# Per-layer unit counts for an expert loop, and six modulations of a two-layer MoE trunk placed elsewhere

### What is the reference?

```python
mod = jnp.dot(jax.nn.silu(c), w_mod) + b_mod          # 6144 columns per layer, for c and c_ctx
sh1, sc1, g1, sh2, sc2, g2 = jnp.split(mod[:, None, :], 6, axis=-1)
h = modulate(rms_norm(x, norm1_g), sh1, sc1)
p = split_columns(jnp.dot(h, w_in))                   # four mixers: retention, GQA, HGRN2, differential
x = x + g1 * jnp.dot(jnp.concatenate([o_ret, o_gqa, o_hg, o_df], axis=-1), w_out)
h2 = modulate(rms_norm(x, norm2_g), sh2, sc2).reshape(b * t, d)
y = routed_moe(h2, ...)                               # 32 experts, top 2 of one group, FF 512
x = x + g2 * y.reshape(b, t, d)
```

### What does the change do?

The counters `landed`, `used` and `spare_landed` exist once per layer, so unused turns do nothing. ScalarE no longer waits for the stores of y; GpSimd does. 14 of the 20 later mods stay in layer 0's dense stage, in other slots. Three (`MOD_LAST`) go into layer 0's dispatch: one behind the sums of squares, two behind the transposes of h2. Three (`MOD_AFTER`) go behind layer 0's last expert, ahead of the transposes of y. The branches of the diff for items 3 to 5 of `MOD_AFTER` have nothing to do, as that list has three items. In layer 0 expert 1 (spare buffers) is now loaded first and expert 0 (ring) after it, since the ring holds the weights of `MOD_LAST`. Several counters of other steps are merged across layers.

```diff
+MOD_AFTER = MOD_LATER[17:]
+MOD_SIDE, MOD_LAST = MOD_LATER[:14], MOD_LATER[14:17]
...
-        mods = [4, 5, 10, 11, 17, 18, 23] + [GQA_SLOT + x for x in (0, 4, 6, 8, 10, 12, 14, 16)] + [df + x for x in (0, 1, 3, 5, 6)]
+        mods = [4, 5, 11, 17, 18] + [GQA_SLOT + x for x in (0, 6, 8, 12, 15)] + [df + x for x in (0, 2, 4, 6)]
...
+LAST_MODS = {
+    "out": [("mod", 0)], "ss2b": [("modT", 0)], "h2t": [("mod", 1), ("mod", 2)], "pos": [("modT", 1), ("modT", 2)]}
+AFTER_MODS = {
+    "experts": [("mod", 0), ("mod", 1), ("modT", 0), ("mod", 2), ("modT", 1), ("modT", 2)],
...
@@ SyncE
+                    load_dense(sp, L, 0, RING, n)
                     sp.wait_ge(sem("y_all_gathered"), 1)
-                load_dense(sp, L, RING if L == 0 else 0, 2 * len(DENSE[L]))
+                load_dense(sp, L, RING, 2 * len(DENSE[L]))
...
-                load_expert(0, 0, None)
+                if L:
+                    load_expert(0, 0, None)
                 sp.wait_ge(sem("mix_read"), L + 1)
                 load_expert(1, 1, None)
+                if L == 0:
+                    load_expert(0, 0, None)
...
-                        with sp.Else():
-                            for i in range(6):
-                                if odd:
-                                    sp.wait_ge(spare_landed[i], (pair + spare_loads[L]) * 16)
-                                    sp.sem_inc(spare_landed[i], 16)
-                                else:
-                                    sp.wait_ge(landed[i], (pair + ring_loads[L]) * 16)
-                                    sp.sem_inc(landed[i], 16)
@@ TensorE
+                modulate_columns(last_mods(L, "out"))
                 spread((L, "ss2b"), (L, "ss2"), 1, lo)
+                modulate_columns(last_mods(L, "ss2b"))
...
+                modulate_columns(last_mods(L, "h2t"))
                 ps = begin(L, "pos")
...
+                modulate_columns(last_mods(L, "pos"))
                 ps = begin(L, "idx")
...
-                    for odd in range(2):
-                        with pe.If(pair * 2 + odd < n):
-                            experts_block(pair, odd)
-                        with pe.Else():
-                            for i in range(6):
-                                pe.wait_ge(used[i], pair * 2 + (odd + base))
-                                pe.sem_inc(used[i], 1)
+                    with pe.If(pair * 2 < n):
+                        experts_block(pair, 0)
+                        with pe.If(pair * 2 + 1 < n):
+                            experts_block(pair, 1)
+                if L == 0:
+                    pe.wait_ge(sem("y_read", L), n + 1)
+                    modulate_columns(mods_after("experts"))
@@ ScalarE
-                act.wait_ge(sem("y_stored", L, 0), ((n + 1) >> 1) * 32 + 32)
-                act.wait_ge(sem("y_stored", L, 1), (n >> 1) * 32 + 32)
-                act.sem_inc(sem("y_all"), 1)
+                if L == 0:
+                    for lu in MOD_AFTER[:3]:
+                        mod_copy(*lu)
@@ GpSimd
-                pool.wait_ge(sem("y_all"), L * PER_LAYER["y_all"] + 1)
+                pool.wait_ge(sem("y_stored", L, 0), ((n + 1) >> 1) * 32 + 32)
+                pool.wait_ge(sem("y_stored", L, 1), (n >> 1) * 32 + 32)
+                pool.sem_inc(sem("gather_turn"), 1)
@@ VectorE
+                if L == 0:
+                    for lu in MOD_AFTER[:3]:
+                        mod_add(*lu)
                 weigh(0)
                 weigh(1)
```

More of the change, by code:

```diff
@@ L76 @@
     qk_arg=18, qk_exp=18, dec=16, dec_free=8, mix_read=1, x_mixed=8,
-    mask=1, idx=1, table=1, scores=1, scores_T=1, y_all=1,
+    mask=1, idx=1, table=1, scores=1, scores_T=1,
     x_done=8, one_hots=1, normed=6)
@@ L160, in side_items @@
         slots[GQA_SLOT + 3 + x].append(("osb", x))
-    for slot, lu in zip(mods, MOD_LATER):
+    assert L or len(mods) == len(MOD_SIDE)
+    for slot, lu in zip(mods, MOD_SIDE):
         slots[slot].append(("mod", *lu))
@@ L170, in dense_order @@
 def dense_order(L):
-    order = [("mod", 0, u) for u in range(MOD_FIRST)] if L == 0 else []
+    order = [("mod", *lu) for lu in ([(0, u) for u in range(MOD_FIRST)] if L == 0 else MOD_AFTER)]
     items = PROJ_FIRST + PROJ_LEAD + [item for slot in side_items(L) for item in slot]
@@ L178, in dense_order @@
             order.append(item)
-    return order + [("out", L, i) for i in range(2)]
+    order += [("out", L, i) for i in range(2)]
+    return order + ([("mod", *lu) for lu in MOD_LAST] if L == 0 else [])
 DENSE = [dense_order(L) for L in range(LAYERS)]
@@ L198, in softmax_pair, with pairs_ahead, norm_number @@
     return n // len(tts), tts[n % len(tts)]
+def pairs_ahead(L):
+    return sum(HEADS * len(token_tiles(x)) for x in range(L))
+def norm_number(name, L):
+    return 2 * L + (name == "ss2")
 def side_jobs(L, slot):
@@ L228, in softmax_jobs, with last_mods, mods_after, mod_jobs @@
     return jobs
+LAST_MODS = {
+    "out": [("mod", 0)], "ss2b": [("modT", 0)], "h2t": [("mod", 1), ("mod", 2)], "pos": [("modT", 1), ("modT", 2)]}
+AFTER_MODS = {
+    "experts": [("mod", 0), ("mod", 1), ("modT", 0), ("mod", 2), ("modT", 1), ("modT", 2)],
+    "ss1": [("mod", 3)], "ss1b": [("modT", 3), ("mod", 4), ("mod", 5)],
+    "first": [("modT", 4)], "second": [("modT", 5)]}
+def last_mods(L, stage):
+    return [(what, *MOD_LAST[n]) for what, n in LAST_MODS[stage]] if L == 0 else []
+def mods_after(stage):
+    return [(what, *MOD_AFTER[n]) for what, n in AFTER_MODS[stage] if n < len(MOD_AFTER)]
+def mod_jobs(items):
+    return [(lm, what, u) for what, lm, u in items]
 def plan_jobs():
@@ L236, in plan_jobs @@
         if L:
-            jobs.append((L, "ss1"))
+            jobs += [(L, "ss1")] + mod_jobs(mods_after("ss1"))
         if L == 0:
@@ L241, in plan_jobs @@
         else:
-            jobs.append((L, "ss1b"))
-        jobs += [(L, *x) for x in PROJ_FIRST + PROJ_LEAD]
+            jobs += [(L, "ss1b")] + mod_jobs(mods_after("ss1b"))
+        for n, x in enumerate(PROJ_FIRST + PROJ_LEAD):
+            jobs.append((L, *x))
+            if L and n < 2:
+                jobs += mod_jobs(mods_after(("first", "second")[n]))
         for m in range(LEVEL_STEPS):
@@ L260, in plan_jobs @@
             jobs += [(L, "h2t", i, half) for half in range(2)]
-        jobs += [(L, "pos"), (L, "idx")]
+        jobs += mod_jobs(last_mods(L, "h2t")) + [(L, "pos")] + mod_jobs(last_mods(L, "pos")) + [(L, "idx")]
+        if L == 0:
+            jobs += mod_jobs(mods_after("experts"))
         for g in segs:
@@ L439, in build_program, with layer_of @@
         first_unit = {what: unit0[L] + 2 * n for L in range(LAYERS) for n, what in enumerate(DENSE[L])}
[L440 to L445, removed]
+        landed_in = [[sem("landed", L, i) for i in range(RING)] for L in range(LAYERS)]
+        used_in = [[sem("used", L, i) for i in range(RING)] for L in range(LAYERS)]
+        spare_landed_in = [[sem("spare_landed", L, i) for i in range(6)] for L in range(LAYERS)]
+        ring_loads = [2 * len(DENSE[L]) // RING for L in range(LAYERS)]
+        def layer_of(n):
+            return sum(1 for x in unit0[1:LAYERS] if n >= x)
         full = [sem("bank_full", i) for i in range(8)]
@@ L485, in down_unit, with load_dense @@
             return ring[:, i, :, :].rearrange("p a n -> p (a n)").rearrange("p (k n) -> p k n", k=2)
-        def load_dense(sp, L, n0, n1):
+        def load_dense(sp, L, n0, n1, blocks=None):
             for m in range(n0, n1):
@@ L494, in load_dense @@
                     release_unit(sp, n - RING)
-                elif n >= RING:
-                    sp.wait_ge(used[n % RING], n // RING + spare_loads[L])
-                sp.dma_start(unit(n), src).then_inc(landed[n % RING], 16)
+                elif L:
+                    sp.wait_ge(used_in[L - 1][n % RING], blocks + ring_loads[L - 1])
+                sp.dma_start(unit(n), src).then_inc(landed_in[L][n % RING], 16)
         last_reader = {}
@@ L513, in release_unit @@
             wait_full(sp, last_reader[n])
-            sp.sem_inc(used[n % RING], 1)
+            sp.sem_inc(used_in[layer_of(n)][n % RING], 1)
         block = ctx.enter_context(nc.Block())
@@ L528, in _ @@
             load_dense(sp, 0, 0, RING)
+            n = None
             for L in range(LAYERS):
+                landed, used, spare_landed = landed_in[L], used_in[L], spare_landed_in[L]
                 if L:
+                    load_dense(sp, L, 0, RING, n)
                     sp.wait_ge(sem("y_all_gathered"), 1)
-                load_dense(sp, L, RING if L == 0 else 0, 2 * len(DENSE[L]))
+                load_dense(sp, L, RING, 2 * len(DENSE[L]))
                 dense_end = unit0[L] + 2 * len(DENSE[L])
                 d = dram[L]
-                base = ring_loads[L] + spare_loads[L]
+                base = ring_loads[L]
                 def load_expert(e, odd, used_before):
@@ L593, in arrived @@
             def arrived(n):
```

(68 more changed lines are left out.)

20 lines of the change are left out of this document (10 added, 10 removed).

### What did one profiled run look like?

The page is one execution under the profiler, slowest core; times in us unless marked ns, Lnnn a source line. Parts: engine busy times, 40 slices in busy tenths (PEclk is TensorE's granted clock), DMA queues, the critical chain, the costliest instruction groups (busy, mean ns, idle before and its releaser), DMA issues. The chain is left out here.

```text
span 2061.0 us, 28611 instructions
## 1 busy us (share of the span) xinstructions
PE 1646.5 (80%) x9586; PEld 891.3 (43%) x9586; DVE 535.5 (26%) x1317; ACT 406.4 (20%) x698; POOL 204.4 (10%) x265
## 2 busy tenths in 40 slices
PE   5999998899858777777774779888859877787774
PEld 3445554444534433333332545554545433333332
DVE  3153732264341011000001233533541101000012
ACT  2231242152211101010111231152321011011011
POOL 2043301000000000000001013200000000000001
PEclk8999997899879999999997799988879999999997
DMA  9823322490449999999995221111149999999993
GB/s 377 287 80 125 127 110 91 163 358 10 190 161 404 409 413 408 409 410 407 403 414 208 103 82 42 74 49 41 62 176 405 416 413 419 417 407 413 416 419 130
DMA packets 86301, 538.40 MB, mean 261 GB/s; under 512 B 12152, under 2 KB 13240, under 8 KB 26208
## 3 DMA queue, kind: packets, MB, share of 16 engines
q1 hardware_dynamic: 69312, 494.44, 59.1%
q0 software_dynamic: 9936, 30.57, 4.5%
q10 hardware_dynamic: 6992, 12.62, 1.6%
HBM read 511.33 MB, written 26.25 MB: 261 GB/s over the span
## 5 line engine op out<-in xcount | busy, mean ns | idle before, releaser
L597 PE MATMUL bank<-ring,featT 128*64 128x256 f32 (+1 forms) x2560 | 370.6, 436 | 97.7 <-DMA ring<-in_w_expert 69.2
L597 PEld LDWEIGHTS bank<-ring,featT 128*64 128x64 f32 x2560 | 176.5, 140 | 280.9 <-DMA ring<-in_w_expert 126.4
L597 PE MATMUL bank<-featT 128*64 128x512 f32 (+5 forms) x1248 | 252.3, 503 | 46.3 <-DVE featT L1907 23.5
L597 PE MATMUL bank<-hT,ring 128*128 128x512 f32 (+1 forms) x672 | 269.6, 560 | 18.6 <-ACT hT L1014 18.6
L1902 DVE TENSOR_TENSOR featT<-featT,bank 128x256 f32<-128x256 f32 x64 | 26.9, 421 | 858.6 <-PE bank L597 845.5
L597 PEld LDWEIGHTS bank<-hT,ring 128*128 128x128 f32 x672 | 133.3, 202 | 143.6 <-issue 127.6
L597 PEld LDWEIGHTS bank<-featT 128*64 128x64 f32 (+2 forms) x1248 | 100.3, 148 | 164.1 <-issue 73.6
L597 PE MATMUL bank<-ring,hT 128*128 128x512 f32 (+1 forms) x256 | 103.7, 559 | 0.0
L597 PE MATMUL bank<-scratch,featT 128*64 128x256 f32 x512 | 63.4, 391 | 39.4 <-DMA scratch<-in_w_expert 38.3
L597 PE MATMUL bank<-featT,ring 128*128 128x512 f32 (+1 forms) x256 | 91.6, 505 | 4.0 <-ACTq L1104 2.2
L1257 POOL TENSOR_TENSOR inv_rms<-mean_sq,minus_half 128x8 f32<-128x8 f32 x22 | 36.0, 1652 | 549.7 <-DVEq L1381 549.7
(11 more groups left out here) (242 smaller groups left out, 1700.8 us busy)
## 6 DMA issues: line engine op xcount, KB each, us to landing
ring<-in_w_expert SPq DMA_DIRECT2D x192, 1024.0 KB, 28.2
featT<-in_w_expert SPq DMA_DIRECT2D x96, 1024.0 KB, 28.6
ring<-in_w_mod SPq DMA_DIRECT2D x48, 1024.0 KB, 8.4
vtok<-in_w_expert SPq DMA_DIRECT2D x32, 1024.0 KB, 27.1
Wst<-in_w_expert SPq DMA_DIRECT2D x32, 1024.0 KB, 27.9
scratch<-in_w_expert SPq DMA_DIRECT2D x32, 1024.0 KB, 28.1
ring<-in_w_in SPq DMA_DIRECT2D x28, 1024.0 KB, 6.8
y_rows<-zeros POOLq DMA_DIRECT2D x1, 12288.0 KB, 48.9
```

The costliest lines, as they stand in the source:

```text
L597: return pe.matmul(out, lhsT, rhs, start=start, stop=stop, skip_group_check=True, **kw)
```

### How fast was the old version?

| what | before |
|---|---|
| median of 3 runs | 2064.92 us (2064.88 to 2069.6) |
| profiled execution | 2062.75 us, span 2061.0 us |
| PE / PEld / DVE / ACT / POOL busy | 80% / 43% / 26% / 20% / 10% |
| layer 0 dense and dispatch | 0 to about 599 us |
| layer 0 experts | about 599 to 1108 us |
| layer 1 dense and dispatch | about 1130 to 1540 us |
| layer 1 experts | to about 2027 us |
| HBM read | 511.33 MB |
| rate in most slices of the expert stages | 402 to 419 GB/s |

### What did the forecast say?

Layer 0's dense stage was taken as bound by TensorE, the expert stages by the weight stream. Gains of 13 (dense stage), 3 (layer 0's tail) and 1 us (layer 1) gave 17 us: 2065 to 2048 us, range 2040 to 2056.

### What happened to the run time?

New time over old: 0.9906, so faster.

| what | before | after |
|---|---|---|
| median of 3 runs | 2064.92 us | 2045.09 us (2044.66 to 2046.1) |
| ratio of the runs after to those before | | 0.9906, 95% interval 0.9886 to 0.9926 |
| profiled execution | 2062.75 us, span 2061.0 us | 2044.66 us, span 2042.9 us |

A second measurement on another chip gave 0.9904 (0.9879 to 0.9930). A stage read from one trace is less sure: the end of layer 0's dense stage lay 7.7 us apart in two traces of the kernel after (532.91 and 540.56 us).

The account below looks back on a forecast made before the run.

Parts of the forecast that it names:

- the two tails: Behind each layer's last expert: without unused turns, layer 0's gathers start 3 us earlier, and layer 1 gains 1 us.
- Six mods of 3.2 us leave a stage bound by TensorE: 19 us of work, 70% of it, 13 us.: Layer 0's dense stage: six mods leave; part of the freed room becomes waiting for VectorE and ScalarE, so 13 us off.
- the very row that gave the cost of a mod: Profile row for TensorE: 36.1 us over 17 mods, 2.1 each, plus 1.05 for its turn, 3.2 us each.
- 37.25 of 40 us: TensorE's busy time in one stretch of layer 0's dense stage, taken as a sign that TensorE bounds it.
- In the dispatch the three mods fall into waiting time; expert 0 arrives before the first block.: Layer 0's dispatch: TensorE waits there anyway; expert 0's weights end near 593 us, before the block at 599.5; cost 0 to 1 us.
- The gathers of layer 0 start 3 us earlier, those of layer 1 by 1 us.: Behind the last experts: GpSimd waits for the stores itself, starting near 1111 us in layer 0; layer 1 has half the unused turns.
- The three mods fit between the last block and the gathered rows.: Layer 0's tail: three mods behind the last expert fit in TensorE's time before the gathered rows; no cost was counted.
- The slower case, expert 0 too late by 20 us: Layer 0's dispatch: ring held by the last mods, first block and stream slip 20 us, giving 2068 us; slower had chance 0.02.

### Why the prediction came out near, with steps that missed

The time, 2045.09 us against 2048, lies in the range of 2040 to 2056, but it came so near by luck. The dense stage of layer 0 gained more than was forecast, by an effect that the forecast did not have; the two tails, forecast 4 us shorter together, came out 4 to 5 us longer; and these errors cancelled.

**The main cause.** The kernel is 19.8 us faster (ratio 0.9906). The largest single part, 11.2 us, is not the TensorE work that the modulation units ("mods") take with them when they leave layer 0's dense stage, but the slots of those that stayed. Before, mods stood in slots 4, 6 and 8 of the first softmax stage, and the ring of weight buffers had room for only two of them behind the last projection chunk; the one in slot 8 waited 4.78 us for its weights, and TensorE ran at half the clock for the 10 us behind. The change left slot 4 empty. With slot 4 taken again in the kernel after, slot 15 left empty for it and the number of mods unchanged, it took 2057.4 us instead of 2046.19 on the same chip, 11.2 us more (ratios to the kernel before 0.9957, interval 0.9936 to 0.9978, and 0.9904, interval 0.9879 to 0.9930), and the mod of slot 8 waited 5.03 us. With three mods moved to the dispatch alone, 17 left in the dense stage and slot 4 taken, the ratio was 0.9965; with slot 4 empty and still 17 left it was 0.9907, as good as the whole change.

**"Six mods of 3.2 us leave a stage bound by TensorE: 19 us of work, 70% of it, 13 us."** As a size for the work this was not far off; the step that failed is that the slots were put at nothing. With slot 4 taken the kernel with six mods fewer in the stage took 8.9 us less than the kernel before (2057.4 for 2066.32), although its layer 0 tail was 4.5 us longer and its dispatch only 1.3 us shorter. That leaves some 12 us for the six mods, an estimate (8.9 + 4.5 - 1.3); in its trace the stage ended 8.3 us earlier (544.65 for 552.97). In the kernel after the stage ended 20.1 us earlier in one trace and 12.4 in another. With three mods taken out and slot 4 kept it ended at 552.99 and 553.20 us in two traces, against 552.97 and 548.94 us in two with all 20, so what three mods bring is not settled. Two signs were in the rows. The 4.8 us wait for the mod weights stood in the very row that gave the cost of a mod, and was not followed to its cause. And "37.25 of 40 us" was read as full use, though the clock beside it was 0.91: the same mod counts as 1.92 us busy at the full clock and as 3.64 us at half, so the busy share does not show time that the clock takes.

**"In the dispatch the three mods fall into waiting time; expert 0 arrives before the first block."** This held. Expert 0's weights were issued behind the mods and TensorE did not wait for them in its first block: the dispatch took 41.0 us instead of 43.1, as the router's matmuls ran at a higher clock (7.83 us instead of 9.72). With these three moved alone, and the counters kept per layer, the kernel gained 0.35% (ratio 0.9965, interval 0.9945 to 0.9985), of which the dispatch gave 1.2 us in the trace; where the rest of that gain lies the traces do not settle.

**"The gathers of layer 0 start 3 us earlier, those of layer 1 by 1 us."** The mechanism was right and the time was not there. With the per-layer counters and GpSimd's own wait alone, the first gather followed the last store's issue in 2.3 us instead of 5.2, but the ratio was 1.001 (0.9986 to 1.0035): the transposes of y now ran in two halves with a gap, and the sums of squares behind them took 13.78 us instead of 10.39. In the kernel after, the tail of layer 0 is even 4.7 us longer than before, and that of layer 1 is 0.7 us longer.

**"The three mods fit between the last block and the gathered rows."** In TensorE's time they do, but their 6 MB of weights do not fit in the DMA queues: the last store landed behind them and the first gather started 6.9 us after its issue. With the weights of these three mods not loaded it started after 2.3 us. So these three brought nothing that can be measured: what their leaving gave in the dense stage went about as a longer tail (44.3 to 45.2 us with them, 40.6 without, 17 mods left and slot 4 empty). With them behind the last expert and 17 in the dense stage, slot 4 taken, the ratio was 0.9991 (0.9970 to 1.0012), and moving them there on top of the dispatch mods left the time at 2046.2 us, once slot 4 was empty.

**The sum.** 13 + 3 + 1 = 17 us was forecast. By ratios to the kernel before (of 2065 us), each with some 4 us to either side, the chain of experiments reads: dispatch mods with the counters 7 us (0.9965), the slots 12 us more (0.9907), the mods behind the last expert 0 to 1 us more (0.9904 to 0.9906). The slower case, expert 0 too late by 20 us, did not come.

What stays open: how the 11.2 us are made up. The wait itself is 5.0 us of them. Stretches at half the clock stand also in kernels without the wait (0.50 from 395 to 400 us in the kernel after), so what part of the rest follows from the wait is not shown. The two kernels with 17 mods differ in more than slot 4 (one has seven mods in the first softmax stage, the other five), and the one with 14 and slot 4 taken also lost slot 15; slot 4 is what both pairs share, and the wait shows in each of the five traces that have it and in none of the four that do not. That the split transposes, and not something else, keep the clock low through the sums of squares was not tried on its own.

### What carries over to other kernels?

Where weights come in order through a small ring, ask of each user in its slot how many units stand between it and the last unit that is held; one unit placed too early in that order cost 11.2 us here, more than the 9.6 us of TensorE work in three units. Read a busy share only beside the granted clock, and treat a single wait of 5 us in a "full" engine as the first suspect. Before a stage is compared between two kernels by one trace each, look at how far it differs between two traces of one kernel; here that was 7.7 us. Work moved into a gap takes its loads with it: here they landed on the one small store that everything waited for.

### What did the runs show of the hardware?

After 4.78 us without a matmul the granted clock was at half (0.50, 1.2 GHz) for the next 10 us, and the same mod took 3.64 us instead of 1.92; from 410 us it was 1.00 again (2.4 GHz). The Trainium skill, page "TensorE: Matmul & The Clock Gate", part 1 on the HAM clock gate, says that "the default state is throttled, and activity releases the throttle"; this stretch agrees. In another the clock stayed at half while TensorE was busy: in the sums of squares after the change, 64 matmuls with an output of one column, it is busy 4.74 of 5 us and then 5.00 of 5 us and is granted half the clock in both stretches (length; PE, PEld, DVE, ACT, POOL busy; clock, DMA share, GB/s):

```profile
1117.00:1122.00 5.00, 4.74 (x23) 4.77 (x23) 2.93 (x7) 2.00 (x4) 0.00 (x0) 0.51 1.01 428
1122.00:1127.00 5.00, 5.00 (x25) 5.00 (x24) 0.00 (x0) 1.89 (x3) 0.00 (x0) 0.50 0.86 365
```

The first gather waits for the last two stores of y; it started 2.3 us after their issue when no mod weights were in flight, and after 6.9 us with up to 6 MB of them on the way. And from its last expert matmul to the first one behind the loop TensorE took 4.38 us with turns that do nothing, for which the trace shows no wait. Before, with 16 unused turns that still wait on and raise counters, 23.88 us of idle are put down to its sequencer; with empty turns alone it was idle for 17.74 us at that place, and waited for VectorE.
